# Loras by alternating row halves with early exponentials, sample value rows by DMA, and squares summed on GpSimd

## The edit

1. Loras. The three rounds become one loop over four feature tiles. In each, products of the lower 64 rows (decay) and of the upper 64 rows (a) alternate; four PSUM banks a tile, tiles alternating between two sets. The key norms are spread after that into banks 0 to 3, and the gate products come last. The first exponentials of the recurrence move from its start to before the gate copies, and the sigmoid's table is loaded by a small activation earlier. Half of the bonus input moves from GpSimd to VectorE, as one instruction a tile.
2. Norm ahead of the second layer. GpSimd adds seven of the eight squares; TensorE multiplies the sum and the last square alone, and runs the first q, k, v tile beside. The low parts of x are formed inside `dve_ple`.
3. Retention. Row choice, value split and their matmuls go. The value rows of a head are turned, copied by ScalarE, written to DRAM, and read back broadcast over 128 partitions, in four transfers of 512 KB a head, issued by ScalarE. VectorE reads them from SBUF. The sum over the sample states moves from the start of the step to just before the state product.

```diff
 (pe_tiles)
-            for k in range(12):
...
+            for j in range(4):
+                if j == 1:
+                    pe.wait_ge(*nd2.at("out"))
+                if j >= 2:
+                    pe.wait_ge(s_lc, 2 * j - 2)
+                w = V("w2a2", j * P, P)
                 for hf in range(2):
...
+                    for n, r in enumerate([slice(0, 64), slice(64, P)]):
+                        mm = pe.matmul(ps[:, 4 * (j % 2) + 2 * n + hf, 0:HALF], w[r], ua[r, 12, cols(hf)],
+                                       start=True, stop=True)
+                        if hf == 1:
+                            mm.then_inc(s_lp, 1)
+            pe.wait_ge(s_lc, 6)
+            for i in range(4):
...                                          (the spread of the key norms, into banks 0 to 3)
+                mm.then_inc(s_kn, 1)
+            for j in range(4):
+                pe.wait_ge(s_lc, 8 if j < 2 else 8 + j - 1)
...                                          (the gate products)
 (act_tiles)
+            act.wait_ge(*nd2.at("rinv"))
+            a.activation(sdummy, sdummy, ACT.Sigmoid)
+            for j in range(4):
...                                          (sigmoid, sigmoid, factor of a tile)
             act.wait_ge(s_out, MIXER_STORES)
             act.wait_ge(s_cso, 16)
+            act.wait_ge(s_kn, 4)
+            act.wait_ge(s_cum, 4 * NG)
+            for h in range(2):
+                act_decays(act, h, 0)
+            for j in range(4):
...                                          (copies of the gate products)
 (dve_tiles)
+                if j >= 2:
+                    dve.wait_ge(s_kp, j + 1)
+                    v.scalar_tensor_tensor(bon_all[:, j, :], ua[:, j, 1:TP + 1], V("rk", j), k_, ALU.mult,
+                                           ALU.mult).then_inc(s_bind, 1)
 (new)
+        def pe_prenorm_summed(pe, n, beside):
+            for kt in range(KD - 1):
+                beside(kt)
+            for sums, w, first in [(ss, (s_xs, KD - 1), True), (hid[:, 31, :], (s_xg, 8 * n + 8), False)]:
+                if not first:
+                    beside(KD - 1)
+                pe.wait_ge(*w)
+                for hf in range(2):
+                    mm = pe.matmul(ps[:, 4 + hf, 0:HALF], C("mean_d"), sums[:, hf * HALF:(hf + 1) * HALF],
+                                   start=first, stop=not first)
+            mm.then_inc(s_st, 1)
+        def pool_prenorm_sum(pool, n):
+            for kt in range(KD - 1):
+                pool.wait_ge(s_xg, 8 * n + kt + 1)
+                if kt == 0:
+                    nc.gpsimd.tensor_copy(ss, hid[:, 24, :]).then_inc(s_xs, 1)
+                else:
+                    pool.wait_ge(s_xs, kt)
+                    nc.gpsimd.tensor_tensor(ss, ss, hid[:, 24 + kt, :], ALU.add).then_inc(s_xs, 1)
 (act_ret, first step of a head)
-                    a.activation(vrows[0:24], ps[0:24, B_S, :], ACT.Copy).then_inc(s_vrc, 1)
+                    a.activation(vrows, ps[0:NS, B_S, :], ACT.Copy).then_inc(s_vrc, 1)
+                    act.wait_ge(s_vrc, h + 1)
+                    act.dma_start(v_dram[h], vrows).then_inc(s_vrd, 16)
+                    act.wait_ge(s_vrd, 16 * (h + 1))
+                    for q in range(2):
+                        if spread_after[h][q]:
+                            act.wait_ge(s_up, 4 * spread_after[h][q])
+                        for pair in range(2):
+                            b = 4 * q + 2 * pair
+                            act.dma_start(v_spread(h, q, pair), v_dram[h][b:b + 2].rearrange("j n -> (j n)").partition_broadcast(P)
+                                          ).then_inc(s_vb[q], 16)
 (dve_ret)
+                dve.wait_ge(s_vb[g // 2], 32 * (h + 1))
                 for j in range(4):
-                    if j % 2 == 0:
-                        after(ep, ["va", "vb"][j // 2])
                     r = ring[:, 4 * (s % 2) + j, :]
-                    v.scalar_tensor_tensor(r, ps[:, B_S + j % 2, :],
+                    v.scalar_tensor_tensor(r, v_spread(h, g // 2, j // 2)[:, j % 2 * CDV:(j % 2 + 1) * CDV],
 (pe_ret)
-                next(tile)
-                next(tile)
-                after(ed, "s")
-                for j in range(4):
-                    if j == 2:
-                        next(tile)
-                        pe.wait_ge(s_up, 4 * s + 2)
-                    b = 4 * (g // 2) + j
-                    mm = pe.matmul(ps[:, B_S + j % 2, :], pick[:, b:b + 1].to_broadcast([P, P]), vrows,
-                                   start=True, stop=True)
-                    if j % 2:
-                        mm.then_inc(*ep.step(["va", "vb"][j // 2]))
+                for _ in range(3):
+                    next(tile)
 (dve_ple)
+                if lyr == 0 and mt >= 2:
+                    low(mt - 2)
```

More of the change, by code:

```diff
@@ L73 @@
     ("tri16", 3 * SUB), ("tri", 2 * SUB), ("near", 2 * SUB), ("ident64", SUB), ("reset", P), ("neg", P), ("sel", 4 * P),
-    ("cos", T), ("sin", T), ("rmask", CH * P), ("qdec", CH * P), ("kdec", CH), ("pick", NS)])
+    ("cos", T), ("sin", T), ("rmask", CH * P), ("qdec", CH * P), ("kdec", CH)])
 def shape_constants():
@@ L118, in shape_constants @@
     put("kdec", np.stack([np.exp((L - 1 - i) * g) for g in lg], 1) * CDK ** -0.5)
-    put("pick", np.tile(np.eye(NS, dtype=f), (P // NS, 1)))
     return c
@@ L238, in program @@
         under_slot0 = sbr("under_slot0", SLAB)
-        vrows, v3, pick = sbr("v_rows", CDV), sbr("v_split", 4 * 24), sbr("row_choice", NS)
-        v3 = v3[:, :].rearrange("p (e n) -> p e n", e=4)
-        vrows, pick = vrows[:, :], pick[:, :]
+        vrow_t = sb("v_rows", CDV)
+        vrows = vrow_t[0:NS, :]
+        v_dram = [nc.dram_tensor(f"v_rows_head{h}", (NS, CDV), F32).ap() for h in range(CH)]
         wh_t, wl_t = sbr("w_high", 2 * CHUNK), sbr("w_low", 2 * CHUNK)
@@ L290, in program @@
         s_sq = sem("square_ready")
+        s_xs = sem("x_squares_summed")
         s_ss = sem("square_summed")
@@ L453, in program @@
         omka, rn, rn32 = r0.take(4), r0.take(32), r0.take(P)
+        sdummy = r0.take(1)
         nsum, nvar = r0.take(32), r0.take(32)
@@ L494, in program @@
         s_cum, s_tb, s_kn = sem("decays_cumulated"), sem("key_factor_ready"), sem("key_norms_spread")
-        s_kp, s_bin = sem("keys_mixed"), sem("bonus_input_ready")
+        s_kp, s_bin, s_bind = sem("keys_mixed"), sem("bonus_input_first_half"), sem("bonus_input_second_half")
         keyed = Steps(sem("keys_normalised"), ["kkn", "kka"])
@@ L669, in dve_rwkv, with act_decays @@
             in_rounds(half)
+        def act_decays(act, h, g):
+            b = halves_of_heads[h]
+            cum = sig[:, 2 * h:2 * h + 2, L * g:L * g + L]
+            nc.scalar.activation(b.pp[g % 2], by_sub(cum), ACT.Exp, scale=-C0).then_inc(*ready_a[h].step("p"))
+            if g:
+                act.wait_ge(*ready_d[h].at("kt", g - 1))
+            nc.scalar.activation(b.qq, cum, ACT.Exp, scale=C0).then_inc(*ready_a[h].step("q"))
         def act_rwkv(act):
@@ L676, in half @@
                 X, Y, W = rw_first(h), rw_first(h) + 2, rw_first(h) + 3
[L678 to L684, removed]
                 for g in range(NG):
@@ L704, in half @@
                             act.wait_ge(*rd.at("end", g - 1))
-                        decays(g + 1)
+                        act_decays(act, h, g + 1)
                     after(rp, "bk")
@@ L732, in half @@
                     yield
-            act.wait_ge(s_one, 5)
-            act.wait_ge(s_cum, 4 * NG)
             in_rounds(half)
@@ L750, in pool_rwkv @@
             pool.wait_ge(s_shf, NA + 1)
-            for j in range(4):
+            for j in range(2):
                 pool.wait_ge(s_kp, j + 1)
@@ L795, in half @@
                     mm.then_inc(*rp.step("gram_b"))
-                    pe.wait_ge(s_bin, 4 * h + 4)
+                    pe.wait_ge(*((s_bind, 2) if h else (s_bin, 4)))
                     pe.matmul(ps[:, Y, 0:256], C("ones64"), th(bon_all, h, g), start=True,
@@ L1631, in dve_tiles @@
             for j in range(4):
-                dve.wait_ge(s_lc, j + 1)
+                dve.wait_ge(s_lc, 2 * j + 1)
                 for g in range(NG):
@@ L1638, in dve_tiles @@
                 dve.wait_ge(s_kn, j + 1)
-                v.scalar_tensor_tensor(kkr[:, j, :], k_, V("kk", j), ps[:, 4 + j, :], ALU.mult,
+                v.scalar_tensor_tensor(kkr[:, j, :], k_, V("kk", j), ps[:, j, :], ALU.mult,
                                        ALU.mult).then_inc(*keyed.step("kkn"))
@@ L1679, in act_tiles @@
             act.wait_ge(s_one, 1)
-            for k in range(12):
[L1681 to L1687, removed]
-                    if j == 2:
[L1689 to L1694, removed]
+            pair = lambda j, n: ps[:, 4 * (j % 2) + 2 * n:4 * (j % 2) + 2 * n + 2, 0:HALF]
+            act.wait_ge(*nd2.at("rinv"))
+            a.activation(sdummy, sdummy, ACT.Sigmoid)
+            for j in range(4):
+                act.wait_ge(s_lp, 2 * j + 1)
```

(93 more changed lines are left out.)

## What the kernel has to compute

```python
# layer 0, RWKV: small projections ("loras"), decay, key factors
w_log = -softplus(-(w0 + tanh(wd) @ w2)) - 0.5;  decay = exp(-exp(w_log))
a = sigmoid(a0 + ad @ a2)
g = sigmoid(gd) @ g2
kk = heads(k * kkw);  kk = kk / max(norm(kk), 1e-12)
k = k * (1.0 + (a - 1.0) * ka)
bonus = sum(r * k * rk, -1) * v
# layer 1 begins with a norm
xn = x * rsqrt(mean(x * x) + eps) * g
# retention, a step per chunk of 128 positions (prompt) or per token (samples)
o = ((q @ k.T) * mask) @ v + (q * q_dec) @ S
S = c_dec * S + (k * k_dec).T @ v
```

## Where the time went without the edit

| what | value |
|---|---|
| median of 3 runs | 2028.61 us (2028.58 to 2031.22) |
| the profiled execution | 2029.7 us, span 2027.9 us |
| busy: TensorE, VectorE, ScalarE, GpSimd | 94%, 48%, 32%, 4% |
| mean granted TensorE clock of the span | 0.964 of full speed |
| granted clock 302 to 333 us (loras) and 333 to 346 us | 0.51 and 0.61 |
| granted clock 1221 to 1251.5 us (retention steps) | 1.00 |
| share of the DMA engines' time, 1221 to 1236 us | 0.58 |

### One profiled run, no edit

How to read it: one execution, slowest core, us unless ns; L and a number is a source line. 1 busy time by engine, 2 the same in 40 slices (tenths; PEclk the granted TensorE clock), 3 DMA queues, 4 the chain that set the end, 5 groups by cost and what they waited for, 6 DMA issues and landing times.

```text
span 2027.9 us, 40218 instructions
## 1 busy us (share of the span) xinstructions
PE 1914.0 (94%) x17123; PEld 1792.1 (88%) x17123; DVE 966.7 (48%) x1532; ACT 654.9 (32%) x905; POOL 71.3 (4%) x70
## 2 busy tenths in 40 slices
PE   7999988998989999999999899999998999999999
PEld 6988876887769999999899866667998899999988
DVE  5656545566154323432656555556622642244244
ACT  4333213332133323322431133345322432233232
POOL 0000013010100000001000000000011000000100
PEclk9999976998889999999999999999999999999999
DMA  5331110001403223333133244454322133223321
GB/s 188 100 117 43 40 44 1 3 3 67 157 24 101 86 90 94 93 92 107 52 124 93 83 156 179 177 194 146 90 89 91 53 93 92 86 91 93 95 91 64
DMA packets 44760, 186.91 MB, mean 92 GB/s; under 512 B 5480, under 2 KB 5992, under 8 KB 39272
## 3 DMA queue, kind: packets, MB, share of 16 engines
q1 hardware_dynamic: 44648, 185.27, 27.9%
HBM read 160.48 MB, written 24.77 MB: 91 GB/s over the span
## 4 chain that ended last, share of the span: by engine, by line
PE 88%; DVE 8%; ACT 2%; issue 2%; DMA 0%; DVEq 0%; SPq 0%; ACTq 0%; POOL 0%; POOLq 0%
PE ps L2172 55%; PE ps L2058 8%; PE ps L1715 3%; PE ps L336 3%; PE ps L772 2%; PE ps L2329 2%; PE ps L2123 1%; DVE h_a L1946 1%; PE ps L2133 1%; PE ps L2117 1%; PE ps L1740 1%; PE ps L354 1%; PE ps L2113 1%; PE ps L2070 1%; ACT w_high L2159 1%
## 5 line engine op out<-in xcount | busy, mean ns | idle before, releaser
L2163 DVE TENSOR_TENSOR w_low<-slot,w_high 128x1024 fp32r<-128x1024 f32 x240 | 293.7, 1224 | 494.1 <-ACT w_high L2159 494.1
L2159 ACT ACTIVATE w_high<-slot 128x1024 fp32r<-128x1024 f32 x240 | 254.1, 1060 | 742.1 <-PE ps L2172 687.8
L2172 PE MATMUL ps<-x_high,w_high 128*128 128x260 f32 x1616 | 330.9, 286 | 6.6 <-issue 5.1
L2172 PE MATMUL ps<-x_high,w_low 128*128 128x260 f32 x1616 | 326.0, 283 | 0.0
L2172 PE MATMUL ps<-x_low,w_high 128*128 128x260 f32 x1616 | 325.6, 283 | 0.0
L2172 PE MATMUL ps<-hidden_high,w_high 128*128 128x260 f32 x1536 | 310.8, 283 | 0.1
L2172 PE MATMUL ps<-hidden_high,w_low 128*128 128x260 f32 x1536 | 309.5, 283 | 0.0
L2172 PE MATMUL ps<-hidden_low,w_high 128*128 128x260 f32 x1536 | 309.0, 283 | 0.0
L2172 PEld LDWEIGHTS ps<-x_high,w_high 128*128 128x128 f32 x1616 | 251.7, 189 | 9.2 <-issue 7.6
L2172 PEld LDWEIGHTS ps<-x_high,w_low 128*128 128x128 f32 x1616 | 249.6, 189 | 0.0
L2172 PEld LDWEIGHTS ps<-x_low,w_high 128*128 128x128 f32 x1616 | 249.2, 189 | 0.0
(11 more groups left out here) (544 smaller groups left out, 2499.6 us busy)
## 6 DMA issues: line engine op xcount, KB each, us to landing
slot<-in_w SPq DMA_DIRECT2D x240, 512.0 KB, 3.8
h_a<-in_rst SPq DMA_DIRECT2D x16, 1024.0 KB, 4.9
out_rst_o<-h_a SPq DMA_DIRECT2D x16, 1024.0 KB, 3.9
slot<-in_w SPq DMA_DIRECT2D x2, 2048.0 KB, 10.0
h_a<-in_x SPq DMA_DIRECT2D x4, 520.0 KB, 5.3
h_a<-in_x SPq DMA_DIRECT2D x1, 2080.0 KB, 8.0
out_y<-h_a SPq DMA_DIRECT2D x8, 260.0 KB
con<-in_con SPq DMA_DIRECT2D x1, 2062.0 KB, 15.8
```

What stands on the lines that cost most here:

```text
L2159: nc.scalar.activation(wh[c % 2], raw[c % 4], ACT.Copy).then_inc(s_wh, 1)
L2163: nc.vector.tensor_tensor(wl[c % 2], raw[c % 4], wh[c % 2].bitcast(F32), ALU.subtract).then_inc(s_wl, 1)
L2172: mm = pe.matmul(ps[:, 2 * par + hf, 0:HALF], w[c % 2][:, at], y(kt, hf), start=(start and kt == 0 and w is wh and y is x), stop=(stop and ...
```

## On the chip

New time over old: 0.9826, so faster.

The changed kernel takes 1995.64 us (median of 4 runs, 1989.87 to 1998.97) against 2029.91 us before (4 runs): 34.3 us less, ratio 0.9826 with a 95% interval of 0.980 to 0.9853.

What follows compares the result with a forecast made beforehand. TensorE was taken to set the pace in retention, loras and the squares before the second layer, with VectorE taking over in retention. Savings of 22 + 5.5 + 9.5 = 37 us gave 1991 us, range 1977 to 2007.

Steps and rivals of the forecast that it cites:

- Retention, forecast 22 us saved, 13.2 us a step: Retention steps: row-choice matmuls and waits go, 43.6 us at most; twelve later steps at 13.2 us instead of 14.95; 22 us saved.
- VectorE alone takes over the pace: Retention step: VectorE's line slightly exceeds the tile, turns and scores TensorE puts between, and the tile waits for VectorE's eviction.
- The forecast's sum of 7.15 us: Retention step, VectorE from state matmul to decayed q: 1.22 + 4 x 0.71 + 0.69 + 1.23 + 0.48 + 0.28 + 0.41 us.
- First step of a head, forecast some 2 us for the trip through memory: Retention, first step of each head: memory round trip and broadcast on ScalarE's queue, 2 us or so beyond what is hidden.
- The rival way to slower, 20 us of waiting a head behind the loaded queues: Retention: broadcasts queued behind state and weight loads hold VectorE and TensorE some 20 us a head; near 2070 us; slower 0.03.
- Norm of the second layer, forecast 5.5 us saved: Squares before the second layer: sixteen products in 7.01 us become four in 1.75 us; 5.5 us saved.
- the first q, k, v tile fills the wait for the sum: Before the second layer: with four products remaining, the first tile fills TensorE's wait; part of the 5.5 us saved.
- Loras, forecast 9.5 us saved: Small projections before the recurrence: alternating row halves may overlap, where sixteen 64-row products ran in sequence; 9.5 us saved.
- ScalarE's sigmoids set that loop: Loras: if alternating halves overlap, ScalarE's sigmoids set about 11 us.
- norm spreads and then gate products: Loras, after the sigmoids: norm spreads of 4 x 1.9 us, then gate products of 4 x 2.1 us, then the first chunk.
- The forecast had 25.1 us there: Loras to recurrence: loras start at 302.4 us and the first chunk begins near 327.5.
- its own terms, 11 + 7.6 + 8.4 = 27.0 us: Loras: sigmoids about 11 us, norm spreads 4 x 1.9 us, gate products 4 x 2.1 us, one after another.

## Review

### Why the prediction was right in size and partly wrong in its steps

The main cause of the gain is the retention. With its part of the change alone the kernel took 2006.27 us against 2029.23 us, 23.0 of the whole 34.3 us. Spreading each sample's value row by TensorE cost four products and a wait for VectorE inside every step; with the rows broadcast by DMA into SBUF the later steps went from 14.95 to 13.18 us (13.8 us in the last head). The forecast was 1991 us for all (1977 to 2007); 1995.64 us was measured. Step by step:

- **Retention, forecast 22 us saved, 13.2 us a step: 22.4 us and 13.18 us.** Right in size, incomplete in cause. The step that failed is that VectorE alone takes over the pace, by its line from the state matmul to the decayed q. Leaving out half of the sample updates should then have shortened the step, and it stayed at 13.18 us. Forming the next chunk's low part later, alone, left it at 13.18 us as well. Both together gave 12.73 us, which is TensorE's own work. So two paths tie: updates, eviction, tile; and ScalarE's high part of the next weight chunk, VectorE's low part of it, decayed k and q, output products. The forecast's sum of 7.15 us had parts of both in one line, and it named the eviction too, so its number came out, in part by luck. The 22.4 us are also one execution's: the same 16 steps took 230.0 us in the profile of the retention's part alone and 226.2 us in the run with GpSimd's additions cut, not 223.3.
- **First step of a head, forecast some 2 us for the trip through memory: 2.6 us at the second head, 1.1 to 3.3 us at the four.** With broadcasts of rows already in memory the second head's first step took 12.9 us instead of 15.5 us, and all 16 steps 213.8 us instead of 223.3. The rival way to slower, 20 us of waiting a head behind the loaded queues, was far from it: in no run did a broadcast hold VectorE for more than 5.9 us.
- **Norm of the second layer, forecast 5.5 us saved: 0.7 us.** The products did shrink, from 7.01 us to 2.49 us, where 1.75 us was forecast; half of them ran at the low clock, in 1.60 us. The step that failed is that the first q, k, v tile fills the wait for the sum. GpSimd's additions now run just when VectorE adds the layer's last residual: that addition took 1.68 us instead of 0.70, the last low part came late, TensorE waited 1.79 us for it, and its granted clock was 0.57 for the next 4 us (0.50 is 1.2 GHz, 1.00 is 2.4 GHz). With GpSimd's additions cut to 8 columns the addition was 0.70 us, the wait 0.81 us, the clock 1.00, and the stretch 2.6 us shorter. The other 2 us or so of the miss were not taken apart; 0.81 us and 0.6 us of waits for low parts are in them. The Trainium skill, "SBUF — State Buffer", section "SBUF: two separate sides", says that GpSimd and a VectorE instruction with two SBUF inputs take turns for a shared pair of ports, one blocking the other for a whole instruction. The traces agree: 1.68 us with a 1.30 us GpSimd addition beside it, ending 0.57 us after it, and 0.70 us without.
- **Loras, forecast 9.5 us saved: 11.6 us.** The overlap of the row halves is real (sixteen records in 3.84 us, where sixteen in one half took 6.71 us, both at a granted clock of 0.50), and as forecast ScalarE's sigmoids set that loop, 2.0 us a tile. The step that failed is the path behind it, norm spreads and then gate products. The spreads were put at 4 x 1.9 us, their time at a granted clock of 0.50; they ran in 3.72 us at 1.00. The gate products, put at 8.4 us, took 5.55 us at 0.70 and ended at 322.6 us, while the first chunk factor started at 327.17 us, behind VectorE's work on the keys. So that work sets the end, and the recurrence starts 22.9 us after the first lora product. The forecast had 25.1 us there, and its own terms, 11 + 7.6 + 8.4 = 27.0 us, do not add up to it. This part was read from the two traces and not run alone.

The measured terms, 22.4 + 0.7 + 11.6 = 34.7 us, come from one profiled pair; the medians differ by 34.3 us. In that pair the stretch before the loras, which holds no changed instruction, was 3.5 us longer, and so the spans differ by 30.7 us only. That the forecast of 37 us came so near is in part luck: the norm was put 4.8 us too high and the loras 2.1 us too low.

### What to carry to other kernels

When a wait inside a loop is taken out, add up every path from one round to the next, by engine; here two had the same length within the trace's resolution, and removing either showed nothing. Before a sum is moved to GpSimd, look which VectorE instruction with two SBUF operands will run beside it: the move took 4.5 us of products off TensorE (7.01 to 2.49 us), and all but 0.7 us of that came back, for the most part as waits and a lower clock. A trip through DRAM for a broadcast costs little where it is hidden; here it shows once a head, with 1.1 to 3.3 us.

### What the runs showed that was not expected

- The lora products were at a granted clock of 0.50 before (0.53 from 323 to 333 us); in the new order the spreads ran at 1.00, so that 64 records took 3.72 us where 16 had taken 1.9 to 2.0 us.
- In the profiled execution of the retention's part alone, 512 KB broadcasts landed after 5.1 us at one head and after 9.4 and 9.6 us at two others. At the late heads the state products of the first and second step lay 21.4 and 21.3 us apart, at the early one 14.5 us. A 1 MB state load and a 512 KB weight load ran on the other queue beside the early and the late ones; while the late ones ran, the DMA engines moved 300 to 450 GB/s most of the time. Why some land late stays open.
- Two rings tied at 13.18 us, 0.45 us above TensorE's own 12.73 us.
